# Encoder layer on eight cores: Fourier gate section moved last, channel transform once per unit, one more tile by DMA transposes

**Profiler page.** One profiled execution on the slowest core, in us unless ns is written; L12 is line 12 of the kernel. 1 busy time (PEld: TensorE's weight loads), 2 busy tenths in 40 slices (PEclk: granted clock), 3 DMA queues, 4 the chain that ended last, 5 costly groups with the idle time before them and its releaser, 6 DMA issues.

```text
span 1271.7 us, 19607 instructions; the slowest of 8 cores (1258.6 to 1271.7 us)
## 1 busy us (share of the span) xinstructions
PE 1222.0 (96%) x6280; PEld 579.1 (46%) x6280; DVE 631.9 (50%) x973; ACT 464.8 (37%) x790; POOL 347.8 (27%) x430
## 2 busy tenths in 40 slices
PE   6799999999999999989999999999999999999997
PEld 1354544444444455545444444444444444444443
DVE  0384265364755578845354434544545544344434
ACT  1483412323323377834333233234223322332322
POOL 0231132730421332201812313214128223132121
PEclk9899999999999999999999999999999999999999
DMA  9999795234425287656321513313354224133111
GB/s 281 268 238 185 170 170 156 77 116 133 166 83 193 89 265 266 220 162 149 80 88 66 133 51 85 98 58 93 116 111 112 93 67 133 50 89 95 64 70 66
DMA packets 86898, 165.54 MB, mean 130 GB/s; under 512 B 35594, under 2 KB 48266, under 8 KB 85646
## 3 DMA queue, kind: packets, MB, share of 16 engines
q1 hardware_dynamic: 76382, 137.93, 34.5%
q0 software_dynamic: 9120, 17.96, 9.3%
q10 hardware_dynamic: 1296, 8.40, 1.9%
HBM read 143.41 MB, written 31.47 MB: 138 GB/s over the span
## 4 chain that ended last, share of the span: by engine, by line
PE 83%; DMA 8%; POOL 3%; DVE 2%; issue 2%; ACT 1%; ACTq 0%; SPq 0%; DVEq 0%; POOLq 0%
PE ps L700 42%; PE ps L622 13%; PE ps L505 6%; PE ps L798 5%; PE ps L792 5%; PE ps L710 5%; DMA arena<-w_ada 2%; PE ps L462 2%; DMA arena<-Gd 2%; DMA arena<-w_out 2%; POOL arena L803 1%; DMA arena<-xA 1%; POOL arena L695 1%; PE ps L515 1%; DMA Gd<-arena 1%
## 5 line engine op out<-in xcount | busy, mean ns | idle before, releaser
L700 PE MATMUL ps<-arena 128*128 128x512 bf16 x2688 | 607.9, 382 | 2.5 <-DVE arena L749 1.7
L700 PEld LDWEIGHTS ps<-arena 128*128 128x128 bf16 x2688 | 263.3, 98 | 322.5 <-issue 24.8
L784 ACT ACTIVATE arena<-ps 128x512 bf16<-128x512 f32 x192 | 113.3, 596 | 283.4 <-PE ps L700 260.4
L803 POOL TENSOR_TENSOR arena<-arena 128x512 bf16<-128x512 bf16 x84 | 115.2, 1371 | 250.9 <-DVE arena L801 250.9
L622 PE MATMUL ps<-arena 128*128 128x512 bf16 x768 | 171.6, 379 | 7.8 <-POOL arena L803 6.8
L795 DVE TENSOR_TENSOR arena<-ps,arena 128x512 bf16<-128x512 f32 x96 | 66.3, 691 | 224.8 <-PE ps L792 224.6
L408 POOL TENSOR_TENSOR stat<-stat,eps_sb 128x1 f32<-128x1 f32 (+1 forms) x114 | 26.3, 231 | 381.8 <-ACT arena L633 296.3
L630 DVE TENSOR_TENSOR arena<-ps,arena 128x512 f32<-128x512 f32 x96 | 65.4, 689 | 115.1 <-PE ps L622 115.1
L622 PEld LDWEIGHTS ps<-arena 128*128 128x128 bf16 x768 | 74.4, 98 | 100.2 <-issue 12.5
L633 ACT ACTIVATE arena<-arena 128x1024 bf16<-128x1024 f32 x48 | 50.7, 1057 | 173.8 <-DVE arena L630 173.6
L421 ACT ACTIVATE arena<-arena 128x1024 bf16<-128x1024 f32 x96 | 101.2, 1054 | 25.3 <-DMA arena<-xA 18.2
(11 more groups left out here) (81 smaller groups left out, 912.5 us busy)
## 6 DMA issues: line engine op xcount, KB each, us to landing
arena<-xB SPq DMA_DIRECT2D x96, 512.0 KB, 4.8
arena<-xA SPq DMA_DIRECT2D x48, 512.0 KB, 6.3
yu<-arena SPq DMA_DIRECT2D x48, 512.0 KB, 2.8
arena<-w_ada SPq DMA_DIRECT2D x24, 512.0 KB, 5.5
arena<-w_in POOLq DMA_DIRECT2D x9, 1024.0 KB, 15.2
arena<-w_ada ACTq DMA_DIRECT2D x8, 1024.0 KB, 23.4
Gd<-arena SPq DMA_DIRECT2D x48, 128.0 KB, 4.6
arena<-Gd SPq DMA_DIRECT2D x12, 512.0 KB, 6.9
```

Of the source, the lines that this page charges most:

```text
L700: S.pe([lambda e, kc=kc: e.matmul(ps[b][:], lhsT=w_in_sb[:, sec, kc, col:col + 128], rhs=tb.hT[:, kc, :], start=(kc == 0), stop=(kc == 7)) ...
L784: S.op("act", lambda e, b=b, so=so: e.activation(out=bv(so, 512), in_=ps[b][:], func=AF.Sigmoid), reads=[("ps", b)], writes=gk(so, 1024))
L803: S.op("pool" if dmc < 7 else "dve", lambda e: e.tensor_tensor(out=tb.mg[:, dmc, :], in0=tb.mg[:, dmc, :], in1=bv(sl[1], 512), op=ALU.add) ...
```

**Timings so far.**

| what | value |
|---|---|
| time, median of 3 runs | 1269.81 us (1269.53 to 1270.5) |
| the profiled execution's own time | 1273.23 us |
| its span, slowest core (all: 1258.6 to 1271.7) | 1271.7 us |
| TensorE matmul busy | 1222.0 us, 96% |
| VectorE, ScalarE, GpSimd busy | 631.9 (50%), 464.8 (37%), 347.8 (27%) us |
| mean granted TensorE clock, slowest core | 0.985 |
| chain that ended last | TensorE 83%, DMA 8%, GpSimd 3%, VectorE 2%, issue 2% |

**Reference program.**

```python
h = rmsnorm(x, norm_g) * (1.0 + scale[:, None, :]) + shift[:, None, :]   # shift, scale, gate from silu(c) @ w_ada + b_ada
z = h @ w_in
a, ga, u, v, gb, ma, mb = jnp.split(z, IN_SPLITS, axis=-1)               # 512 x 5, 1024 x 2
# fourier_branch: per group of 128 channels
f = jnp.fft.fft2(a4, axes=(1, 3), norm="ortho").real
y_a = (jnp.einsum("bsgc,gcd->bsgd", f, w_fmix) + b_fmix).reshape(B, S, 512) * silu(ga)
# sgu_branch: position mixing inside chunks of 128
y_b = u * (einsum("hpq,bnqhc->bnphc", w_s, layernorm(v)) + b_s) * silu(gb)
merged = sigmoid(ma) * (y_a @ w_pa) + sigmoid(mb) * (y_b @ w_pb)
x + gate * (merged @ w_out)                                              # then rmsnorm(., final_g)
```

**Modification.**

- The order of sections in a tile becomes v, silu(gb), u, the SGU mix, silu(ga). Each group of silu(ga) is followed by the Fourier gate of the group before it.
- The channel transform was four matmuls of 256 columns per group and tile, accumulating real and imaginary parts in PSUM. Now `z_tr` multiplies all of a unit's `Zv` once by the cosine and the sine table (six matmuls of 352 columns per group), and writes the results back over `Zv`. VectorE adds or subtracts the two parts per tile (`fourier_gate`), through a scratch in `O_TYB`. The negated sine table goes.
- `z_tr` runs inside the silu(ga) section of tile 0 (unit 0), tile 4 (unit 1) and tile 5 (unit 2).
- Tile 3's rows are transposed by DMA, as those of tiles 5 to 11 are already (`byd`), and modulated on VectorE, instead of 32 TensorE transposes with evictions.
- The first output group of a `split` chunk (after such tiles, and in the last tile) is issued as six matmuls and two, instead of seven and one. The junk output of the squares goes to `O_XSR` in some tiles; two gate products on `w_out` come one step earlier.
- The position transform's blocks (`s3s`, `s3j`) are placed in other sections, and at the start the weights of section 4 are loaded ahead of section 3.

```diff
--- before.py
+++ after.py
@@ -201,7 +201,7 @@
 O_CSW = O_FG + 4096
-O_F = O_CSW + 3072
+O_F = O_CSW + 2048
 O_WST = O_F + 512
@@ -320,7 +320,7 @@
     fg_bc = fv(O_FG, 1024)
-    csw = bv(O_CSW, 1536).rearrange("p (g v d) -> p g v d", g=4, v=3)
+    csw = bv(O_CSW, 1024).rearrange("p (g v d) -> p g v d", g=4, v=2)
     F_sb = bv(O_F, 128)
@@ -383,9 +383,7 @@
                  reads=["tab2"] + ck, writes=[("ps", b)])
-            S.op("act", lambda e, g=g, b=b: e.activation(out=csw[:, g, 0:2, :].rearrange("p v d -> p (v d)"), in_=ps[b][:, 0:256], func=AF.Copy),
-                 reads=[("ps", b)], writes=[("csw", g)])
-            S.op("act", lambda e, g=g, b=b: e.activation(out=csw[:, g, 2, :], in_=ps[b][:, 128:256], func=AF.Copy, scale=-1.0),
+            S.op("act", lambda e, g=g, b=b: e.activation(out=csw[:, g].rearrange("p v d -> p (v d)"), in_=ps[b][:, 0:256], func=AF.Copy),
                  reads=[("ps", b)], writes=[("csw", g)])
@@ -622,7 +620,7 @@
                 start=(dmc == 0), stop=(dmc == 7)) for dmc in range(8)]
-            cut = 7 if split and half == 0 else 0
+            cut = 6 if split and half == 0 else 0
             if cut:
@@ -630,9 +628,10 @@
                 reads=[("ps", b)] + hk, writes=hk)
-        S.op("act", lambda e: e.activation(out=bv(O_TYB, 1024), in_=xv, func=AF.Square, scale=0.03125,
+        jo = O_TYB if T in (0, 1, 3) else O_XSR + 6144
+        S.op("act", lambda e: e.activation(out=bv(jo, 1024), in_=xv, func=AF.Square, scale=0.03125,
                                            accum_out=stat[:, 0, si:si + 1]),
-             reads=xk, writes=[("st", si)] + gk(O_TYB, 2048))
+             reads=xk, writes=[("st", si)] + gk(jo, 2048))
         rstd(1, stat[:, 0, si:si + 1], stat[:, 1, si:si + 1], [("st", si)], [("st1", si)])
@@ -730,12 +729,25 @@
 
-    def u_section(tb):
+    def u_section(tb, between=None):
         for fc in range(4):
...
                  reads=[("ps", b)] + sk, writes=sk)
+            if between:
+                between(fc)
+
+    def ga_section(tb, u, t, between=None):
+
+        def after_group(fc):
+            if between:
+                between(fc)
+            if fc:
+                fourier_gate(tb, u, t, fc - 1)
+
+        silu_section(tb, SEC["GA"], tb.sga, tb.a, after_group)
+        fourier_gate(tb, u, t, 3)
 
@@ -754,25 +766,32 @@
 
-    def fourier_out(tb, u, t):
+    def z_tr(uz, g):
+
+
+        for r in range(2):
+            zr = Zv[:, uz, g, r].rearrange("p s w -> p (s w)")
+            for c in range(3):
+                b = newbank()
+                zc = zr[:, c * 352:(c + 1) * 352]
+                S.pe([lambda e, b=b, zc=zc, r=r: e.matmul(ps[b][:, 0:352], lhsT=csw[:, g, r, :], rhs=zc, start=True, stop=True)],
+                     reads=[("z", g, uz), ("csw", g)], writes=[("ps", b)])
+                evict(zc, ps[b][:, 0:352], [("ps", b)], [("zq", g, uz, r, c)])
+
+    def fourier_gate(tb, u, t, g):
         uz = (1, 0, 1)[u]
         s0, s1 = 4 * t, (4 * t + 8) % 16
-        for g in range(4):
-            b = newbank()
-            fw = lambda r: Zv[:, uz, g, r, s0:s0 + 4, 0:64]
-            mi = lambda r: Zv[:, uz, g, r, s1:s1 + 4, 2:66]
-            pv = ps[b][:].rearrange("p (s h w) -> p s h w", s=4, h=2)
-            lo, hi = pv[:, :, 0, :], pv[:, :, 1, :]
-            S.pe([lambda e, g=g, o=lo, r=fw(0): e.matmul(o, lhsT=csw[:, g, 0, :], rhs=r, start=True, stop=False),
-                  lambda e, g=g, o=lo, r=fw(1): e.matmul(o, lhsT=csw[:, g, 1, :], rhs=r, start=False, stop=True),
-                  lambda e, g=g, o=hi, r=mi(0): e.matmul(o, lhsT=csw[:, g, 0, :], rhs=r, start=True, stop=False),
-                  lambda e, g=g, o=hi, r=mi(1): e.matmul(o, lhsT=csw[:, g, 2, :], rhs=r, start=False, stop=True)],
-                 reads=[("z", g, uz), ("csw", g)], writes=[("ps", b)])
-            v = tb.sga[:, g, :]
-            sk = gk(tb.a + 1024 * g, 1024)
-            S.op("dve", lambda e, b=b, g=g, v=v: e.scalar_tensor_tensor(
-                out=v, in0=ps[b][:], scalar=bfm_sb[:, g:g + 1], in1=v,
-                op0=ALU.add, op1=ALU.mult), reads=[("ps", b), "tab2"] + sk, writes=sk)
+        tf = fv(O_TYB, 512)
+        tv = tf.rearrange("p (s h w) -> p s h w", s=4, h=2)
+        rk = [("z", g, uz)] + [("zq", g, uz, r, c) for r in range(2) for c in range(3)]
+        for h, sl, w0, op in ((0, s0, 0, ALU.add), (1, s1, 2, ALU.subtract)):
+            S.op("dve", lambda e, h=h, sl=sl, w0=w0, op=op: e.tensor_tensor(
+                out=tv[:, :, h, :], in0=Zv[:, uz, g, 0, sl:sl + 4, w0:w0 + 64], in1=Zv[:, uz, g, 1, sl:sl + 4, w0:w0 + 64], op=op),
+                reads=rk + ["tyf"], writes=[("tyh", h)] + (gk(O_TYB, 2048) if h == 0 else []))
+        v = tb.sga[:, g, :]
+        sk = gk(tb.a + 1024 * g, 1024)
+        S.op("dve", lambda e: e.scalar_tensor_tensor(out=v, in0=tf, scalar=bfm_sb[:, g:g + 1], in1=v, op0=ALU.add, op1=ALU.mult),
+             reads=gk(O_TYB, 2048) + [("tyh", 0), ("tyh", 1), "tab2"] + sk, writes=sk + gk(O_TYB, 2048) + ["tyf"])
 
@@ -879,7 +898,7 @@
         2: lambda: w_sec(2, after=[("aq", 1, 11)]),
-        3: lambda: (w_sec(3, after=[("aq", 1, 15)]), w_sec(4), w_s_load(), w_sec(5)),
+        3: lambda: (w_sec(4, after=[("aq", 1, 15)]), w_s_load(), w_sec(3), w_sec(5)),
     }
@@ -955,22 +974,21 @@
     silu_section(T0, SEC["GB"], T0.sgb, T0.b)
-    silu_section(TB1, SEC["GB"], TB1.sgb, TB1.b, lambda fc: s3s(fc // 2) if fc % 2 == 0 else None)
-    silu_section(T0, SEC["GA"], T0.sga, T0.a, lambda fc: s3s(2 + fc // 2) if fc % 2 == 0 else None)
+    silu_section(TB1, SEC["GB"], TB1.sgb, TB1.b, lambda fc: s3s(0) if fc == 3 else None)
+    u_section(T0, lambda fc: s3s(1 + fc // 2) if fc % 2 else None)
     channel_tables()
...
     w_sec(8)
-    silu_section(TB1, SEC["GA"], TB1.sga, TB1.a)
+    u_section(TB1, lambda fc: s3s(3) if fc == 1 else None)
+    for tb in pair:
+        sgu(tb)
     w_out_load()
...
     gate_load(1, 1)
-    for tb in pair:
-        u_section(tb)
-    for i, tb in enumerate(pair):
-        sgu(tb)
-        fourier_out(tb, 0, i)
+    ga_section(T0, 0, 0, lambda fc: z_tr(1, fc))
+    ga_section(TB1, 0, 1)
     merge_gates(T0, 0)
@@ -989,12 +1007,13 @@
     sc = []
+    mul_order = ((0, 1), (2, 3), (4,), (5,), (6,), (7,), (), ())
     for dmc in range(8):
...
         if dmc < 7:
-            for k in ((0, 1) if dmc == 0 else (dmc + 1,)):
+            for k in mul_order[dmc]:
                 gate_mul(XS[3], k)
@@ -1027,7 +1046,7 @@
         isA = T == 3
-        byd = T >= 4
+        byd = T == 2 or T >= 4
         if T == 4:
@@ -1056,17 +1075,18 @@
         after(0)
-        silu_section(tb, SEC["GB"], tb.sgb, tb.b, s3j if T == 4 else None)
+        silu_section(tb, SEC["GB"], tb.sgb, tb.b, (lambda fc: s3j(fc - 1) if fc else None) if T == 4 else None)
         after(1)
-        silu_section(tb, SEC["GA"], tb.sga, tb.a, (lambda fc: s3j(4 + fc)) if T == 4 else None)
+        u_section(tb, (lambda fc: s3j(3 + fc)) if T == 4 else None)
+        if T == 4:
+            s3j(7)
         after(2)
-        u_section(tb)
+        sgu(tb)
+        ga_section(tb, u, t, (lambda fc: z_tr(0, fc)) if T == 4 else (lambda fc: z_tr(1, fc)) if T == 5 else None)
         after(3)
...
             x_load(1, rowsB(nxt, 1))
-        sgu(tb)
-        fourier_out(tb, u, t)
         finish()
```

**After the run.** About level: a run takes 0.21% less time than it did.

The changed kernel took 1266.94 us against 1269.53 us for the kernel before (medians of 15 runs each), a ratio of 0.9979 with a 95% interval of 0.9971 to 0.9988: 2.6 us faster, where 16.3 had been forecast. The profiled execution took 1266.18 us, its slowest core (core 3 here, core 1 before) has a span of 1264.6 us.

What follows compares the result with a forecast made beforehand. TensorE was taken to bound the kernel, busy 1222.0 of 1271.7 us. The terms 10.2 + 2.1 + 4.5 + 2.0 - 2.5 gave 16.3 us saved, so 1253.5 us, range 1246.5 to 1260.5.

Steps and rivals of the forecast that it cites:

- Matmul work of the Fourier part: Twelve tiles' Fourier matmuls, 21.0 us, become 72 matmuls of 352 columns, 10.8 us, in three units: 10.2 us saved.
- Tile 3 by DMA transposes: In tile 3, TensorE loses 32 transposes of 65 ns each: 2.1 us saved.
- Output groups in six and two: Final output groups: six matmuls ahead cover GpSimd's additions for groups 6 and 7; 4.5 of 6.8 us waits regained.
- The waits for the SGU operation mostly go: TensorE's 3.2 us of waits for VectorE's SGU operation mostly go, since silu groups draining on ScalarE follow it: 2 us.
- Added work in the three tiles with the transform: Evictions and larger gates: per tile, 2.6 us of matmuls face some 3 us on VectorE, banks turning faster; 2.5 us charged.
- Tables and order at the start: At the kernel's start, the tables and changed order were priced at 0.
- strongest other way: Slower case, 1273 us: granted clock falls in denser stretches, together with delayed last gates; chance of slower 0.03.
- The other side: Shared TYB and added VectorE work delay last gates past merge gates, 1.5 us in twelve tiles; with clock, 1273 us.

**Why the prediction was wrong.**

The main cause first. Doing the channel transform once per unit, with its gates on VectorE, made the kernel about 10 us slower instead of 10 us faster: with the transform alone put back to once per tile, and all other parts of the change kept, the ratio to the kernel before was 0.9898, against 0.9979 for the change as a whole. The saved matmuls were real. They were paid for with new waits of TensorE and with stretches at half clock behind those waits. All other parts together gained 12.9 us (1.02% of 1269.5). The two profiles close the account, as an estimate for their slowest cores: with the transform put back, TensorE's waits are 16.5 us shorter (16.0 for SGU banks and last gates gone, 2.6 less for the tables, 2.1 more for ScalarE), the work lost to half clock is 6.8 us less (3.4 instead of 10.2), and the matmul work is 10.2 us more. That is 13.1 us, and the two spans differ by 13.0; the waits not named here nearly cancel.

- **Matmul work of the Fourier part, 10.2 us less.** Right as matmul work. Six matmuls of 352 columns take 0.89 us from the first's start to the next group's (in tile 5, from 686.35 us on), the 0.15 us each that was assumed, and a plain tile became 2.1 us shorter in every profile that keeps the new transform, 86.7 to 84.6 us, where 1.75 us were the matmuls. With the transform per tile and all else kept it took 85.9 us, so of the 1.75 us only 1.3 reached the time of a plain tile.
- **Tile 3 by DMA transposes, 2.1 us.** Right as far as the runs show it: with the per-tile transform kept, the stage of tile 2, whose end held those transposes, fell from 96.6 to 94.6 us. Of that, the rest of the change is worth 0.8 us in a plain tile, and no run undid this part alone, so its own size is not shown.
- **Output groups in six and two, 4.5 us.** Too much. The waits of the output matmuls for additions fell from 6.8 to 4.4 us (slowest cores), 2.4 us; one more, of 1.0 us for a gate product on `w_out`, went as well. GpSimd's additions are covered, and VectorE's addition of the last group takes their place, 0.25 to 0.6 us in each of nine places.
- **The waits for the SGU operation mostly go, 2 us.** Wrong in the changed kernel, though with the transform put back to once per tile none of them was left. They had been 3.2 us and became 8.7 us (6.3 before the transform's matmuls, 2.4 before silu groups). The step spoke of silu groups behind the SGU mix and left out that six transform matmuls per group stand there as well, each of which takes a bank. In tile 5 the sixth of them waited 1.86 us and the next group 0.80; in unit 0, behind two SGU mixes, five gaps of 0.80 us stood in a row. With the SGU mix moved behind the section in those tiles, the stage of tiles 0 and 1 fell from 180.0 to 174.5 us. In tile 5 about 1 us of the 1.86 was GpSimd's late start, behind small statistics operations.
- **Added work in the three tiles with the transform, 2.5 us.** This is the term that failed. The waits and the half clock that came with the transform cost about 20.5 us, not 2.5: putting it back made the kernel 10.3 us faster although TensorE then had 10.2 us more to do. The term weighed VectorE's work against TensorE's work and found them nearly equal. What held TensorE was not that sum but the order in which banks come free, at GpSimd's 1.11 us for each SGU product, and the wait of the first merge for the last gate: 7.3 us in seven places, 3.8 of them in tile 3, where three accumulations of 1.35 us each stood ahead on VectorE, the gates' scratch was still held by the SGU mix, and each gate had grown from 0.74 to 1.59 us. With the accumulations moved behind the section, in a kernel that had the two other reliefs too, this wait was 0.28 us and the stage of tile 3 was 4.3 us shorter. VectorE's own work did not bind: with the SGU mix moved, no wait for its casts of the transform appeared.
- **Tables and order at the start, 0.** Wrong. The position transform's last blocks moved behind the channel tables, so TensorE came to the tables 38.6 us after tile 0's first v matmul instead of 42.3 (core 1 in both), and waited 3.5 to 6.1 us for their load, by core. Moved back behind the next section, the tables cost nothing, but a later wait grew by 2.8 us, and the kernel gained 3.8 us.
- **The clock.** The prediction had a falling clock only in its strongest other way, from "denser stretches". It fell behind the thinnest ones: the granted clock went to half, 1.2 GHz, for 3.4 to 6.8 us after the wait for the tables, in unit 0's transform, and after the waits in tiles 3 and 5, in the first two places on all eight cores, in the last two on seven each. On the profiled core that is up to 10.2 us of work. Where a run took the wait away the half clock went with it: in tile 3 on all eight cores, and with the transform per tile on all eight from 150 to 540 and from 565 to 1230 us. A wait does not always bring it: cores 4 and 7 had the waits of tiles 5 and 3 without it. The Trainium skill, "TensorE: Matmul & The Clock Gate", section "A second HAM failure mode: psum-queue depth-cycling", says that short idle times between groups of matmuls, as banks are cycled, can make the clock swing between its two levels and cost throughput. The trace agrees: five gaps of 0.80 us with single matmuls between them ended in eight matmuls that took 3.52 us instead of 1.89.
- **The other side, each tile's last gate delayed past the merge gates by 1.5 us.** Half right: it came, but on the profiled core as 0.25 to 0.55 us in tiles 6, 7, 9, 10 and 11, 1.8 us in tile 8 and 3.8 us in tile 3 (2.8 to 3.9 by core), 7.3 us together and not 18. In tile 3 the VectorE work ahead of it and the shared scratch explain it; the cause in tile 8 stays open.

With all three waits relieved (tables behind the next section, SGU mix behind silu(ga) in the tiles with the transform, accumulations late in tile 3) and the once-per-unit transform kept, the kernel took 0.9876 of the time before, 15.7 us less. That this is near the 16.3 us forecast is in part luck: the run has edits that the forecast did not price, and still holds 6.4 us of waits that they made. It does show that the new waits, and not the transform's work, used up the gain. It does not show that the transform once per unit pays. Against the kernel with the transform per tile and none of these edits (0.9898, interval 0.9880 to 0.9915) it is 2.8 us ahead with overlapping intervals (0.9861 to 0.9892), and no run gave the per-tile transform the later tables and accumulations. What tile 5 would take without any new wait stays open too; its 91.0 us on seven cores of that run hold 2.8 us of wait, so 88.2 us is an estimate.

**What to carry to other kernels.**

Before matmuls are put into a section because TensorE has less work by it, count the PSUM banks in rotation: each bank wanted there must have been emptied, and the slowest engine behind the emptying (here GpSimd, 1.11 us a bank) sets the pace. Work saved on the bound engine is worth its time only where no wait takes its place, and a wait can be dearer than it is long, since the matmuls behind it can run at half clock: in tile 5 that added 1.4 to 1.7 us to 2.7 us of waits. Relieve the new waits for both variants before one of them is called the faster. When operations are moved from the bound engine to an idle one, look for the tile in which that engine is not idle.

**What the runs showed of the hardware that was not expected.**

- Idle gaps shorter than the half-clock stretch of 3.4 us stood ahead of it: 1.86 and 0.80 us in tile 5 on seven of eight cores, and five gaps of 0.80 us around single 352-column matmuls in unit 0. In plain tiles gaps of 0.25 to 0.6 us left the clock at 1.00, and on core 1 so did one lone gap of 1.85 us in tile 8. The length of one gap does not settle it: with the SGU mix moved, a lone gap of 2.8 us in tile 5 was followed by half clock on one core of eight, while in tile 3 of the changed kernel a gap of 2.8 us was followed by it on four cores and not on a fifth.
- An addition of two bf16 operands of 256 columns with an fp32 result took 420 ns on VectorE. The Trainium skill, "VectorE: DVE Perf Modes", section on the TRN2 errata, has (N + 151)/0.96 ns for an fp32 addition, which gives 424 ns as an estimate for 256 columns. The trace agrees, so the bf16 sources bought nothing with the fp32 scratch. No run here has a bf16 scratch, but an addition on VectorE with all three operands in bf16 (L822 of the changed kernel) took 425 ns for 512 columns, twice as many in the same time.
